# A hybrid decoder trunk: short convolutions by VectorE taps instead of TensorE diagonals, another start, another order of stages

## The diff under test

The 3-tap and the 4-tap convolution become chains on VectorE: one tensor_scalar (multiply, add bias) and then one scalar_tensor_tensor (multiply, add) for each further tap, reading shifted bf16 rows and accumulating in float32 in SBUF. Their matmuls, the diagonals and their turns in the shared PSUM banks are gone; ScalarE makes one copy (the bf16 form of the 4-tap result) where it made two evictions. The first x is loaded in four pieces on two queues, and the first V weights and the constants wait for it; the second and third x are issued later. Matmuls of a projection wait for each normed chunk by itself, where they waited for the last of eight. Half of the squares of a norm go to another buffer. Some ReLUs (3 of 32, for every fourth tile) go to ScalarE. The two tables of places are replaced; in the first tile the GLU and the recurrent projections come ahead of V, K and Q. Only the core of the diff is shown; the rest is other numbers in the tables and waits renamed.

```diff
...
-SCORES = [(2.15, 28.31, 2), (0.63, 26.9, 3), (0.1, 31.01, 3), (-0.51, 30.99, 3)]
-AHEAD = 9
...
+    "pad": -40, "gelu": -30, ("glu", 0): -29, ("glu", 1): -27.04, ("rg", 0): -27, ("rg", 1): -26, "exp": -25.5,
+    ("dg", 0): -25, ("xstore", 0): -24.08, ("bcx", 0): -24, ("bcx", 1): -22.5, "yev7": -20.79, ("v", 0): -20.0,
+    ("v", 1): -19.5, ("v", 2): -19.0, "pr24": -18.78, ("v", 3): -18.5, ("k", 0): -12.0, ("px24", 2): -11.64,
...
+SCORES = [(1.94, 27.71, 2), (0.58, 29.41, 3), (0.52, 30.72, 3), (-1.51, 30.86, 4)]
+AHEAD = 10
+EXTRA = {
+    ("relu", 2): -0.09, ("relu", 1): 0.0, ("relu", 3): 0.0, ("relu", 0): 3.39}
...
+def scalar_relu(m, n):
+
+    share = max(0, min(32, round(EXTRA["relu", (m + 1) % 4])))
+    return n * share // 32 != (n + 1) * share // 32
...
-            for kind in ("k", "q", "rg", "glu", "bcx", "dgs", "dg", "sout", "xc", "bd", "zc", "mean", "cen", "var", "rs", "cout", "ix", "scan"):
+            for kind in ("k", "q", "rg", "glu", "bcx", "conv", "rtap", "stap", "dg", "sout", "xc", "bd", "zc", "mean", "cen", "var", "rs", "cout", "ix", "scan"):
...
-                for grp in ("r", "s", "c"):
-                    step(("conv", grp, c), "conv", i, grp, c)
...
+            step("pad", "pad", i)
+            step("gelu", "table", "gelu_apprx_tanh_and_others", 2 * i)
+            step("exp", "table", "natural_log_exp_and_others", 2 * i + 1)
...
-        dgs = sb("dgs", [128, 7, 128], BF16)
+        sacc = sb("sacc", [128, T], F32)
...
+        def squares(i, gb, g):
+
+            return YT[:, 0:4, :] if g and (gb or i == 0) else sq4[:]
+
+        def after_squares(e, i):
+
+            if i:
+                e.wait_ge(*p_stat.at(("n", i - 1, 16, 1)))
...
+        def first_quarter(e, c):
+
+            e.dma_start(out=xb[0][:, 2 * c:2 * c + 2, :].rearrange("p c t -> p (c t)"), in_=x_d[0][:, 2 * c * T:(2 * c + 2) * T]).then_inc(*d_xf[c].up("in", 16))
+
+        def x_there(e, i):
+
+            if i:
+                e.wait_ge(*d_xl[i % 3].at(i))
+            else:
+                for c in range(4):
+                    e.wait_ge(*d_xf[c].at("in"))
...
+            for half in range(2):
+                first_quarter(e, 2 * half)
...
+                if what == "in" and i == 0 and j == 14:
+                    x_there(pool, 0)
...
-                pe.wait_ge(*v_h.at((key[0], 16, 7) if done is p_hid else (key[1], 0, 7)))
+                normed = (key[0], 16) if done is p_hid else (key[1], 0)
                 for kc in range(7):
+                    pe.wait_ge(*v_h.at(normed + (kc,)))
                     e.matmul(psb[bank][:], lhsT=wt[:, kc, :], rhs=h[:, kc, :], start=(kc == 0), stop=False)
+                pe.wait_ge(*v_h.at(normed + (7,)))
                 e.matmul(psb[bank][:], lhsT=wt[:, 7, :], rhs=h[:, 7, :], start=False, stop=True).then_inc(*done.up(key))
...
-                    i, grp, c = a
-                    if grp == "c":
-                        bank, before = mm_r.take(("conv",) + a, (a_gn, ("zc", i, c)))
-                        pe.wait_ge(*d_st[c].at(i))
-                        pe.wait_ge(*v_dg.at((i, c)))
-                        wait_for(pe, before)
-                        for k in range(8):
-                            for g in range(4):
-                                q = e.matmul(psb[bank][32 * g:32 * g + 32, :], lhsT=dg[:, 4 * k + g, :], rhs=strip[:, g, 28 - 4 * k:28 - 4 * k + T], start=(k == 0), stop=(k == 7))
-                        q.then_inc(*p_conv.up(a))
-                        continue
-                    if grp == "s":
-                        src, taps, ntap, reader = gs, dgs[:, 0:3, :], 3, (v_sc, (i, c))
-                        pe.wait_ge(*v_cx.at((i, c)))
-                        pe.wait_ge(*v_dg.at((i, c, "s")))
-                    else:
-                        src, taps, ntap, reader = gr, dgs[:, 3:7, :], 4, (a_lru, ("xc", i, c))
-                        pe.wait_ge(*a_rg.at(("r", i, c)))
-                        pe.wait_ge(*v_dg.at((i, c, "s")))
-                    pe.wait_ge(*v_pad.at((grp, i, c)))
-                    bank, before = mm_r.take(("conv",) + a, reader)
+                    i, c = a
+                    bank, before = mm_r.take(("conv",) + a, (a_gn, ("zc", i, c)))
+                    pe.wait_ge(*d_st[c].at(i))
+                    pe.wait_ge(*v_dg.at((i, c)))
                     wait_for(pe, before)
-                    for k in range(ntap):
-                        off = 32 - (ntap - 1) + k
-                        q = e.matmul(psb[bank][:], lhsT=taps[:, k, :], rhs=src[:, c, off:off + T], start=(k == 0), stop=(k == ntap - 1))
+                    for k in range(8):
+                        for g in range(4):
+                            q = e.matmul(psb[bank][32 * g:32 * g + 32, :], lhsT=dg[:, 4 * k + g, :], rhs=strip[:, g, 28 - 4 * k:28 - 4 * k + T], start=(k == 0), stop=(k == 7))
...
-            for b in range(3):
-                e.dma_start(out=xb[b][:].rearrange("p c t -> p (c t)"), in_=x_d[b]).then_inc(*d_xl[b].up(b, 16))
+            for half in range(2):
+                first_quarter(e, 2 * half + 1)
...
+                    if i + gb == 0:
+                        act.wait_ge(*d_xf[2 * g].at("in"))
+                        act.wait_ge(*d_xf[2 * g + 1].at("in"))
...
+                    if g and (gb or i == 0):
+                        after_wout(act, i + 1 if gb else 0)
...
+                elif kind == "hid":
+                    m, n = a
+                    if scalar_relu(m, n):
+                        act.wait_ge(*p_hid.at((m, n)))
+                        if m:
+                            act.wait_ge(*p_y.at((m - 1, 7, 3)))
+                        e.activation(out=hid[:, n, :], in_=psb[hid_r.of((m, n))][:], func=AF.Relu).then_inc(*a_hid.up((m, n)))
...
-                    l = i // 4
-                    ps = psb[mm_r.of(("conv", i, "r", c))]
-                    act.wait_ge(*p_conv.at((i, "r", c)))
+                    act.wait_ge(*v_tap.at((i, "r", c)))
                     if i or c:
                         act.wait_ge(*p_bd.at(("x",) + ((i, 0) if c else (i - 1, 1))))
-                    e.activation(out=xcb[:], in_=ps[:], func=AF.Identity, bias=pc(l, 38 + c), scale=1.0).then_inc(*a_lru.up(("xcb", i, c)))
-                    if c:
-                        act.wait_ge(*v_lru.at(("ix", i, 0)))
-                    else:
-                        after_posts(act, i, 0)
-                        if i % 4 >= 2:
-                            act.wait_ge(*p_gate.at(("g", i, 1)))
-                    e.activation(out=R[:, 0, :], in_=ps[:], func=AF.Identity, bias=pc(l, 38 + c), scale=1.0).then_inc(*a_lru.up(("xc", i, c)))
+                    e.copy(out=xcb[:], in_=R[:, 0, :]).then_inc(*a_lru.up(("xcb", i, c)))
...
-                elif kind == "dgs":
+                elif kind in ("rtap", "stap"):
                     i, c = a
                     l = i // 4
-                    dve.wait_ge(*d_cb.at("in"))
-                    if c:
-                        dve.wait_ge(*p_conv.at((i, "r", 0)))
-                        dve.wait_ge(*p_conv.at((i, "s", 0)))
-                    elif i:
-                        dve.wait_ge(*p_conv.at((i - 1, "r", 1)))
-                        dve.wait_ge(*p_conv.at((i - 1, "s", 1)))
-                    for at, n, base in ((0, 3, 110), (3, 4, 116)):
-                        w = par[:, l * NPL + base + c * n:l * NPL + base + (c + 1) * n]
-                        q = e.tensor_tensor(out=dgs[:, at:at + n, :], in0=identb.unsqueeze(1).broadcast_to([128, n, 128]), in1=w.unsqueeze(2).broadcast_to([128, n, 128]), op=ALU.mult)
-                        q.then_inc(*v_dg.up((i, c, "s")))
+                    if kind == "rtap":
+                        src, acc, n, base, bias = gr, R[:, 0, :], 4, 116, pc(l, 38 + c)
+                        dve.wait_ge(*a_rg.at(("r", i, c)))
+                        if c:
+                            dve.wait_ge(*v_lru.at(("ix", i, 0)))
+                            dve.wait_ge(*a_lru.at(("xcb", i, 0)))
+                        else:
+                            after_posts(dve, i, 0)
+                            if i % 4 >= 2:
+                                dve.wait_ge(*p_gate.at(("g", i, 1)))
+                    else:
+                        src, acc, n, base, bias = gs, sacc[:], 3, 110, 0.0
+                        dve.wait_ge(*v_cx.at((i, c)))
+                        if i or c:
+                            dve.wait_ge(*v_sc.at((i, 0) if c else (i - 1, 1)))
+                    dve.wait_ge(*v_pad.at((kind[0], i, c)))
+                    for k in range(n):
+                        rows = src[:, c, 33 - n + k:33 - n + k + T]
+                        w = pc(l, base + c * n + k)
+                        if k == 0:
+                            q = e.tensor_scalar(out=acc, in0=rows, scalar1=w, scalar2=bias, op0=ALU.mult, op1=ALU.add)
+                        else:
+                            dve.wait_ge(*v_tap.at((i, kind, c, k - 1)))
```

(110 more changed lines are left out.)

37 lines of the change are left out of this document (6 added, 31 removed), and 29 rows, old and new, of tables (ALONE, AT).

## The computation

```python
def block(x):
    h = rms_norm(x, pre_mix_g)
    u = h @ w_in                                   # 1024 -> 2560 columns
    u_conf, u_sc, u_att, u_lru = jnp.split(u, ...)
    # A: z = val * sigmoid(gate); z = conv31(z) + b; group norm; silu
    y_a = conformer_conv_mixer(u_conf, ...)
    # B: b_gate * causal_depthwise_conv(c_gate * xs, conv_w)      (3 taps)
    y_b = short_conv_mixer(u_sc, sconv_w)
    # C: causal attention over the own block of 256 and the top 3 past blocks
    y_c = moba_attention(u_att)
    # D: xc = causal_depthwise_conv(xr, conv_w) + conv_b          (4 taps)
    #    r, i = sigmoid(block_diag(xc, wa, ba)), sigmoid(block_diag(xc, wx, bx))
    #    a = exp(-8 r softplus(-lam)); h = scan(a, sqrt(1 - a*a) * i * xc)
    #    h * gelu(gate)
    y_d = rglru_mixer(u_lru, ...)
    x = x + rms_norm(concat([y_a, y_b, y_c, y_d]) @ w_out, post_mix_g)
    h = rms_norm(x, pre_mlp_g)
    return x + rms_norm(square(relu(h @ w1)) @ w2, post_mlp_g)

# 4 layers; x: (8, 2048, 1024) float32; depthwise conv: y[t] = sum_k w[k] * x[t - (K-1) + k]
```

## Baseline

| what | before |
|---|---|
| time, median of 3 runs | 3218.61 us |
| profiled execution: time / span | 3212.57 us / 3211.0 us |
| TensorE busy | 3054.7 us (95%), 15200 matmuls |
| VectorE busy | 1776.3 us (55%), 3339 instructions |
| ScalarE busy | 1489.8 us (46%), 2547 instructions |
| TensorE share of the chain that ended last | 83% |
| building the diagonals on VectorE (L1000), 32 + 32 instructions | 17.7 + 21.9 us |
| ScalarE's largest group, the exponentials of the scores (L751) | 318.0 us |

### One profiled run, no edit

The page is one execution under the profiler, slowest core; times in us unless marked ns, Lnnn a source line. Parts: engine busy times, 40 slices in busy tenths (PEclk is TensorE's granted clock), DMA queues, the critical chain, the costliest instruction groups (busy, mean ns, idle before and its releaser), DMA issues.

```text
span 3211.0 us, 50814 instructions; the slowest of 8 cores (3204.2 to 3211.0 us)
## 1 busy us (share of the span) xinstructions
PE 3054.7 (95%) x15200; PEld 1394.3 (43%) x15200; DVE 1776.3 (55%) x3339; ACT 1489.8 (46%) x2547; POOL 781.7 (24%) x1484
## 2 busy tenths in 40 slices
PE   5699999999999999999999999999999999999987
PEld 2244444444444444444444444444444444444433
DVE  2555564655647365563755657455483655645462
ACT  3653454644435354463534536356353535546311
POOL 2022222122222222212222221222222222221221
PEclk9699999999999999999999999999999999999999
DMA  9299989989999998979999998997999999897896
GB/s 213 41 137 132 171 137 145 167 126 177 154 161 160 144 183 127 167 126 143 194 136 174 149 159 151 141 174 120 165 164 145 186 134 168 139 148 132 129 149 116
DMA packets 260389, 480.25 MB, mean 150 GB/s; under 512 B 34848, under 2 KB 56224, under 8 KB 259744
## 3 DMA queue, kind: packets, MB, share of 16 engines
q0 software_dynamic: 212544, 386.49, 81.5%
q10 hardware_dynamic: 17136, 67.12, 7.0%
q1 hardware_dynamic: 30448, 23.39, 2.9%
HBM read 812.02 MB, written 33.55 MB: 263 GB/s over the span
## 4 chain that ended last, share of the span: by engine, by line
PE 83%; ACT 5%; issue 5%; DVE 4%; DMA 2%; SPq 1%; DVEq 0%; ACTq 0%; POOL 0%; POOLq 0%
PE ps L438 32%; PE ps L625 26%; PE ps L614 7%; PE ps L439 4%; PE ps L538 3%; PE ps L556 3%; PE ps L476 2%; PE ps L566 2%; PE ps L582 1%; DVE sb_hid L1028 1%; PE ps L599 1%; ACT sb_pt L751 1%; DMA sb_R<-sb_gc 1%; DMA sb_wb<-w_in 1%; SPq L381 1%
## 5 line engine op out<-in xcount | busy, mean ns | idle before, releaser
L422 POOL DMA_DIRECT2D sb_wb<-w x1024 | 540.4, 528 | 1736.0 <-PE ps L439 1239.5
L625 PE MATMUL ps<-sb_hid,sb_wb 128*128 128x512 bf16 x4096 | 906.3, 379 | 23.9 <-ACT sb_sq L865 23.5
L438 PE MATMUL ps<-sb_hB,sb_wb 128*128 128x512 bf16 x3584 | 858.4, 379 | 34.1 <-DVE sb_hid L1030 26.3
L625 PEld LDWEIGHTS ps<-sb_hid,sb_wb 128*128 128x128 bf16 x4096 | 398.8, 98 | 508.6 <-issue 31.8
L438 PEld LDWEIGHTS ps<-sb_hB,sb_wb 128*128 128x128 bf16 x3584 | 341.5, 98 | 463.2 <-issue 89.3
L438 PE MATMUL ps<-sb_hA,sb_wb 128*128 128x512 bf16 x2016 | 483.6, 380 | 4.9 <-DMA sb_wb<-w_in 3.4
L1028 DVE TENSOR_SCALAR sb_hid<-ps 128x512 bf16<-128x512 f32 x512 | 351.8, 687 | 213.9 <-PE ps L439 212.3
L751 ACT ACTIVATE sb_pt<-ps 128x512 bf16<-128x512 f32 (+3 forms) x640 | 318.0, 531 | 297.5 <-PE ps L538 229.7
L1030 DVE TENSOR_TENSOR sb_hid<-sb_hid,ps 128x512 bf16<-128x512 bf16 x512 | 352.2, 688 | 55.1 <-DVE sb_hid L1028 2.3
L855 ACT COPY sb_R<-ps 128x512 f32<-128x512 f32 x256 | 150.2, 587 | 497.3 <-PE ps L625 352.9
L438 PEld LDWEIGHTS ps<-sb_hA,sb_wb 128*128 128x128 bf16 x2016 | 194.5, 98 | 243.2 <-issue 19.8
(11 more groups left out here) (114 smaller groups left out, 2706.2 us busy)
## 6 DMA issues: line engine op xcount, KB each, us to landing
sb_wb<-w POOLq DMA_DIRECT2D x1024, 256.0 KB, 5.6
sb_wb<-w_in POOLq DMA_DIRECT2D x320, 256.0 KB, 5.8
sb_wb<-w_out POOLq DMA_DIRECT2D x128, 256.0 KB, 5.3
xs<-sb_x ACTq DMA_DIRECT2D x48, 512.0 KB, 9.9
sb_x<-xs ACTq DMA_DIRECT2D x48, 512.0 KB, 10.4
sb_R<-sb_gc SPq DMA_DIRECT2D x512, 33.8 KB, 5.5
out<-sb_x ACTq DMA_DIRECT2D x16, 512.0 KB, 8.7
sb_x<-x ACTq DMA_DIRECT2D x3, 2048.0 KB, 19.4
```

What stands on the lines that cost most here:

```text
L422: e.dma_start(out=wb[slot][:], in_=w_d[l, j]).then_inc(*d_wb[slot].up(key, 16))
L438: e.matmul(psb[bank][:], lhsT=wt[:, kc, :], rhs=h[:, kc, :], start=(kc == 0), stop=False)
L625: q = e.matmul(psb[bank][:], lhsT=wt[:, k, :], rhs=hid[:, 8 * qt + k, :], start=(qt + k == 0), stop=(qt == 3 and k == 7))
```

## Measured

The edit cost 0.62% of the run time.

The kernel did not get faster: the changed kernel takes 1.0062 times the time before, 95% interval [1.0046, 1.0078], which is 3236 and 3239 us beside 3216 to 3219 us. The profiled execution takes 3235.9 us with a span of 3234.4 us; before it was 3212.6 and 3211.0 us.

What follows compares the result with a forecast made beforehand. TensorE was taken to bound the kernel, busy nearly all the time between first and last tile. 3218.6 - 48 - 22 - 6 + 10 gave about 3152 us, 2.1% faster, likeliest between 3118 and 3190 us.

Steps and rivals of the forecast that it cites:

- Saved matmuls: Over the whole kernel, 128 + 96 matmuls leave TensorE's queue at 0.213 us each, saving 48 us.
- Added waits for VectorE: At the hidden pieces, where most taps fall, TensorE waits 10 us more for VectorE, on top of 26.3 us.
- The 224 taps: On VectorE, 224 instructions of at most 0.744 us add 167 us at most, minus some 40 us for the diagonals.
- Start: In the first tile, the pace-setting chain of ScalarE and VectorE starts earlier, saving 22 us.
- The wait for the MLP's normed input (hB): At a tile boundary, the wait for normed hB, 7.5 us in all, mostly goes, saving 6 us.

## Review

### Why the prediction was wrong

The forecast was 3152 us, 2.1% faster: 48 us of matmuls saved, 22 us at the start, 6 us at a tile boundary, minus 10 us of added waits for VectorE. Measured was 0.6% slower: 3236 and 3239 us where the kernel before took 3216 to 3219.

**The main cause: four entries in the new tables of places cost about 61 us, and the sum had no term for them.** This is the step that failed: I took the places as neutral apart from the first tile. With the four put back (last store of x, load of the next x, the first two V products) the same code took 0.9871 of the time before instead of 1.0062. Even so it stays 1.3% below the time before, not 2.1%, as other gains came out smaller than forecast and the taps dearer (below). The rest of the new tables helps: the same code with all the old places took 1.0086. The four entries make two separate faults.

- *x late, 26 us* (1.0062 to 0.9982 with the store and the load of x put back). The last store of the finished x went from about 90 to 114 us of a tile (core 5, counted from the output projection ahead of it), the load that must wait for it from 116-127 to 129-138 us, and it takes 15 to 20 us to land, while the squares that read it are due from about 140 us on. ScalarE stood there 46.5 us in 12 tiles; the exponentials of the scores queued behind it; TensorE waited 34.3 us for them instead of 5 to 6, and its granted clock fell 9 times, to 0.5 (1.2 GHz) between 425 and 430 us. With x put back ScalarE does not stand there and that wait is 13 to 17 us. With the load alone put back 20 of the 26 us came back, and the load then stood for the store. With x late, even leaving out 120 us of VectorE's taps gave only 0.2 points.
- *Weights late, 36 us* (0.9982 to 0.9871 with the V products together again, and measured only with x put back). Two of the four V products moved in among the last MLP matmuls. All four use the same two weight buffers of the eleven, so these were held for 12 us, and GpSimd, which fills buffers in order, stood in front of them (191.7 us instead of 92.7 on core 5) and then issued nine loads at once. The weights came late, and with x put back TensorE waited 40 us for them on the slowest core and 5 us on the fastest; with V together 3 us at most. The time is that of the slowest core.

**Saved matmuls, 48 us: right in kind.** 224 matmuls left, and the last full tile before the end (output projection to output projection, which has few waits in either kernel) went from 204.1-204.3 to 199.2-199.4 us on every core; 3.0 us of that are 14 matmuls at 0.213 us. With x and V right TensorE's busy time on core 3 is 3013.7 us instead of 3051.4, while the clock still falls in places, and the whole kernel gained 41 us.

**Added waits for VectorE, 10 us: mis-sized.** The 224 taps were 153 us of VectorE's work, as forecast (167 at most), and in the changed kernel TensorE's waits for the hidden pieces grew by 11 to 16 us, near the forecast. But that was luck, as TensorE was stopped elsewhere meanwhile. With x and V right they are 43.7 us (core 3; 24.8 before), and leaving out 160 of the taps gives 38 us of time. I had weighed what VectorE has to do in a stretch; the trace points at a chain without a break. The 4-tap chain in the changed kernel, read in the timeline of one tile:

```profile
809.80 0.54 DVE L1048 TENSOR_SCALAR sb_R<-sb_gr,sb_par 128x512 f32<-128x512 bf16 x1
...
810.44 2.46 DVE L1051 SCALAR_TENSOR_TENSOR sb_R<-sb_gr,sb_par,sb_R 128x512 f32<-128x512 bf16 x3
...
812.82 0.68 DVE L1082 TENSOR_SCALAR sb_hid<-ps 128x512 bf16<-128x512 f32 x1
813.61 0.69 DVE L1084 TENSOR_TENSOR sb_hid<-sb_hid,ps 128x512 bf16<-128x512 bf16 x1
...
814.45 1.67 PE L476 MATMUL ps<-sb_hB,sb_wb 128*128 128x512 bf16 x7 [2.29 <-DVE sb_hid L1084]
```

Four taps hold VectorE for 3.0 us; a hidden piece needs 1.4 us of it, and TensorE makes one in 1.7 us with two PSUM banks to put them in. Both banks fill, and TensorE stands for 2.29 us. On this core (core 5) 24 of the 37.7 us of such waits begin during a chain of taps or within 3.5 us of its end. A kernel with the chain broken up was not run, so that the length of the chain, and not the work alone, is what costs is argued and not shown.

**Start, 22 us: mis-sized.** With x and V right the first output projection begins at 108.2 us instead of 113.7, and the second at 268 instead of 278 us (core 3), so at most 10 us came from the start and the first full tile together, and 3 of these are that tile's 14 matmuls. ScalarE's chain in the first tile was only begun earlier: it is busy 17.5 of the 20 us from 80 on (14.8 before), and TensorE is starved behind it as it was.

**The wait for the MLP's normed input (hB), 6 us: failed.** It is 8.8 us after (7.5 before). It is a single wait, where the MLP of the last tile begins, and not one at each boundary. Waiting chunk by chunk let seven matmuls go ahead, 1.67 us of work; the last of the eight chunks is what is late, as VectorE makes it behind work for x:

```profile
3085.28 1.67 PE L476 MATMUL ps<-sb_hB,sb_wb 128*128 128x512 bf16 x7
...
3094.85 0.74 DVE L945 SCALAR_TENSOR_TENSOR sb_hB<-sb_x,sb_par,sb_rst 128x512 bf16<-128x512 f32 x1
...
3095.74 0.58 PE L478 MATMUL ps<-sb_hB,sb_wb 128*128 128x512 bf16 x1 [8.79 <-DVE sb_hB L945]
```

A gain that I had not counted stood beside it: the wait of the last MLP matmuls for ScalarE's squares (23.5 us before) went to nothing with the new places, and stayed away with V put back. Which entry made it go was not run by itself; with all the old places it was back (23.9 us).

### What to carry to other kernels

Where a change carries a new order of stages, price the order: for every in-order queue (ScalarE, GpSimd's loads) look how far each DMA is issued ahead of its first reader, what it must itself wait for, and how long each buffer of a ring is held. When two waits lie in a row on the path, taking one away moves the time into the other: a run that removes a suspected cost and gains nothing has not cleared it until the other is out as well. Size work given to another engine by its longest unbroken chain against the buffers of the engine it feeds, and not by the busy share alone (this one is argued here from one tile's timeline, not tested); and with many cores, look at the slowest one against the rest.

### What the runs showed of the hardware

- The granted clock of TensorE fell to its lower level, 1.2 GHz, 9 times on core 5 between 0.2 and 3.0 ms, where it had not fallen before, each time in or right behind a stretch where TensorE stood waiting, as in the window below; with x put back the mean clock rose from 0.974-0.985 to 0.987-0.989. By the granted clock of all windows of 5 us the nine falls are worth at most 17 us of the 3227 (an estimate), on top of the waits. The Trainium skill, page "TensorE: Matmul & The Clock Gate", section "What's actually happening", has the array's clock at 1.2 GHz when idle and 2.4 GHz when busy; by that rule, the trace agrees (granted 0.5 and 1.0):

```profile
425.00:430.00 5.00, 1.02 (x3) 0.43 (x4) 1.12 (x2) 3.56 (x5) 0.00 (x0) 0.50 0.46 85
```

- One bf16 operand does not make a scalar_tensor_tensor quicker: 751 ns for a tap (bf16 rows, float32 sum) and 744 ns in the kernel before where both tensors are float32, both at 512 columns. The Trainium skill, page "Vector Engine (DVE) Microarchitecture Reference", section "Points that are easy to get wrong", says that this form has half the throughput with two sources in SBUF that aren't bf16; no such step is seen between these two rows, and the measurement decides. A tensor_scalar from bf16 rows took 482 to 540 ns.
- Cores with the same program and the same clock waited for weights between 5 and 40 us in one execution (with both x places put back), and which cores were the slow ones changed from one execution to the next. Why some are slower in landing the same bursts was not tried.
